# Attention loops turned across the change of head, and the residual row added inside the expert loop

## The diff under test

The attention loops now run over tiles 1 to 8 of a head, where tile 8 is the first tile of the next head, on all engines; tile 0 of the first head goes ahead of the loop, and the last head stands outside it. The loops of ScalarE, VectorE and TensorE are all rewritten so; the diff shows ScalarE's and TensorE's of the first attention and TensorE's of the second. In routing, each first-pick slot also gets `root`, the root of the token's mean square, which is zero in the table for second picks. The expert loop keeps `slot_x * root`, which is x1, and adds it to the weighed rows. The last stage then only adds the two gathered rows. A gather waits until the rows of the slot that it overwrites have been kept. The second expert's gate and up loads wait for the first gather. Two small activations load ScalarE's tables ahead of their use.

```diff
...
+                if m == 1:
+                    sp.wait_ge(in_slots[0], 16)
...
+                    pool.wait_ge(s["dve_x1"], i * 2 + (m + 1 + 2 * TT))
...
-            def probabilities(h, end):
-
-                for q in range(TT):
-                    if q >= 1:
-                        act.wait_ge(s["pe_pv"], h * TT + q)
-                    act.wait_ge(s["pe_t"], h * 3 * TT + 3 * q + 2)
-                    act.activation(probT[:, 4:8, :], bank(7), ACT.Copy).then_inc(s["act_pt"], 1)
-                    if q + 1 < TT or not end:
-                        exponentials(h, q + 1)
-
-                act.wait_ge(s["pe_pv"], h * TT + TT)
+            def probabilities(h, q):
+
+                if q >= 1:
+                    act.wait_ge(s["pe_pv"], h * TT + q)
+                act.wait_ge(s["pe_t"], h * 3 * TT + 3 * q + 2)
+                act.activation(probT[:, 4:8, :], bank(7), ACT.Copy).then_inc(s["act_pt"], 1)
 
             exponentials(0, 0)
+            probabilities(0, 0)
+            exponentials(0, 1)
             with act.Fori(0, HEADS - 1) as h:
-                probabilities(h, False)
-            probabilities(HEADS - 1, True)
+                for q in range(1, TT + 1):
+                    probabilities(h, q)
+                    exponentials(h, q + 1)
+            for q in range(1, TT):
+                probabilities(HEADS - 1, q)
+                if q + 1 < TT:
+                    exponentials(HEADS - 1, q + 1)
...
+            act.activation(silu[:, 0, 0:1], root[:, 0:1], ACT.Silu)
...
+            act.activation(rstd[:, 8:9], root[:, 0:1], ACT.Sqrt)
...
-            for n in range(2):
-                step(upper_bits(weight_parts[:, n, 0, :], rc[5 + n]))
-                step(dve.tensor_tensor(weight_parts[:, n, 1, :], rc[5 + n], weight_parts[:, n, 0, :], ALU.subtract))
+            for n, value in enumerate((rc[5], rc[6], root)):
+                step(upper_bits(weight_parts[:, n, 0, :], value))
+                step(dve.tensor_tensor(weight_parts[:, n, 1, :], value, weight_parts[:, n, 0, :], ALU.subtract))
...
-            for n in range(2):
+            for n in range(3):
                 for part in range(2):
-                    ins = dve.tensor_tensor(weight_hot[:, n, :, part, :], tile_hot[:, n, :, :],
+                    ins = dve.tensor_tensor(weight_hot[:, n, :, part, :], tile_hot[:, n % 2, :, :],
                                             column(weight_parts[:, n, part, :]).to_broadcast([P, TT, 32]), ALU.mult)
                     ins.then_inc(s["dve_hot"], 1)
...
-            dve.tensor_tensor(weight_t, weight_t, bank(4, 32, 64), ALU.add).then_inc(s["dve_table"], 1)
+            step(dve.tensor_tensor(weight_t, weight_t, bank(4, 32, 64), ALU.add))
+            step(dve.tensor_copy(residual_of, bank(5, 0, 32)))
+            dve.tensor_tensor(residual_of, residual_of, bank(5, 32, 64), ALU.add).then_inc(s["dve_table"], 1)
...
+            def keep_residual(j, m):
+
+                dve.wait_ge(s["pe_x"], j + (1 + FREE))
+                dve.wait_ge(s["dve_y"], j * 2 + (FREE - 2))
+                dve.tensor_scalar(slot_res[:, m, :], slot_x[:, m, :], residual_of[:, bass.ds(j, 1)], None, ALU.mult)\
+                   .then_inc(s["dve_x1"], 1)
+
             def weigh(j, m, stores):
 
                 dve.wait_ge(y_stored[m], stores * 16 + 16)
+                dve.wait_ge(s["dve_x1"], j + (1 + 2 * TT))
                 for half in range(2):
                     dve.wait_ge(s["pe_down"], j * 2 + (half + 1 + FREE))
                     lo = half * 512
-                    dve.scalar_tensor_tensor(out=slot_y[:, m, lo:lo + 512], in0=bank(6 + half),
-                                             scalar=weight_t[:, bass.ds(j, 1)], in1=res_gate2[:, lo:lo + 512],
-                                             op0=ALU.mult, op1=ALU.mult).then_inc(s["dve_y"], 1)
+                    step(dve.scalar_tensor_tensor(out=slot_y[:, m, lo:lo + 512], in0=bank(6 + half),
+                                                  scalar=weight_t[:, bass.ds(j, 1)], in1=res_gate2[:, lo:lo + 512],
+                                                  op0=ALU.mult, op1=ALU.mult))
+                    dve.tensor_tensor(slot_y[:, m, lo:lo + 512], slot_y[:, m, lo:lo + 512], slot_res[:, m, lo:lo + 512], ALU.add)\
+                       .then_inc(s["dve_y"], 1)
 
             modulate(0, 0)
+            keep_residual(0, 0)
             multiply(0, 0)
             modulate(1, 1)
+            keep_residual(1, 1)
             hidden_out(0, 0)
             with dve.Fori(0, pairs - 1) as i:
+                step.enter(i, 4)
                 for m in range(2):
                     multiply(i * 2 + (m + 1), 1 - m)
                     modulate(i * 2 + (m + 2), m)
                     weigh(i * 2 + m, m, i)
                     hidden_out(i * 2 + (m + 1), 1 - m)
+                    keep_residual(i * 2 + (m + 2), m)
+            step.leave(pairs - 1, 4)
...
-                step(dve.tensor_tensor(x1[:, i, :], x1[:, i, :], parts[:, i % 4, 0, :], ALU.add))
-                dve.tensor_tensor(x1[:, i, :], x1[:, i, :], parts[:, i % 4, 1, :], ALU.add).then_inc(s["dve_moe"], 1)
+                dve.tensor_tensor(x1[:, i, :], parts[:, i % 4, 0, :], parts[:, i % 4, 1, :], ALU.add).then_inc(s["dve_moe"], 1)
...
-            def attend(h, end):
-
-                for q in range(TT):
-                    if q + 1 < TT or not end:
-                        scores(h, q + 1)
-                    if q >= 1:
-                        values(h, q - 1)
-
-                    pe.wait_ge(s["act_p"], h * TT + q + 1)
-                    for r in range(3):
-                        if r == 0 and q >= 1:
-                            pe.wait_ge(s["dve_pt"], h * 2 * TT + 2 * q)
-                        elif r == 1 and q >= 1:
-
-                            pe.wait_ge(s["dve_o"], h * TT + q)
-                        elif r == 2:
-                            pe.wait_ge(s["dve_pt"], h * 2 * TT + 2 * q + 1)
-                        for i in range(4 * r, min(4 * r + 4, AT)):
-                            last = pe.transpose(bank(6 + r % 2, (i % 4) * P, (i % 4) * P + P),
-                                                prob[:, q % 2, i * P:i * P + P], ident[:, :])
-                        last.then_inc(s["pe_t"], 1)
-                values(h, TT - 1)
-
-                pe.wait_ge(s["dve_o"], h * TT + TT)
+            def turn_probabilities(h, q, first):
+
+                pe.wait_ge(s["act_p"], h * TT + q + 1)
+                for r in range(3):
+                    if r == 0 and not first:
+                        pe.wait_ge(s["dve_pt"], h * 2 * TT + 2 * q)
+                    elif r == 1 and not first:
+
+                        pe.wait_ge(s["dve_o"], h * TT + q)
+                    elif r == 2:
+                        pe.wait_ge(s["dve_pt"], h * 2 * TT + 2 * q + 1)
+                    for i in range(4 * r, min(4 * r + 4, AT)):
+                        last = pe.transpose(bank(6 + r % 2, (i % 4) * P, (i % 4) * P + P),
+                                            prob[:, q % 2, i * P:i * P + P], ident[:, :])
+                    last.then_inc(s["pe_t"], 1)
 
             scores(0, 0)
+            scores(0, 1)
+            turn_probabilities(0, 0, True)
             with pe.Fori(0, HEADS - 1) as h:
-                attend(h, False)
-            attend(HEADS - 1, True)
+                for q in range(1, TT + 1):
+                    scores(h, q + 1)
+                    values(h, q - 1)
+                    turn_probabilities(h, q, False)
+            for q in range(1, TT):
+                if q + 1 < TT:
+                    scores(HEADS - 1, q + 1)
+                values(HEADS - 1, q - 1)
+                turn_probabilities(HEADS - 1, q, False)
+            values(HEADS - 1, TT - 1)
+            pe.wait_ge(s["dve_o"], HEADS * TT)
...
+            near_scores(0, 1)
+            turn_near(0, 0)
             with pe.Fori(0, HEADS - 1) as h:
-                near_attend(h, False)
-            near_attend(HEADS - 1, True)
+                for q in range(1, TT + 1):
+                    near_scores(h, q + 1)
+                    near_values(h, q - 1)
+                    turn_near(h, q)
+            for q in range(1, TT):
+                if q + 1 < TT:
+                    near_scores(HEADS - 1, q + 1)
+                near_values(HEADS - 1, q - 1)
+                turn_near(HEADS - 1, q)
+            near_values(HEADS - 1, TT - 1)
+            pe.wait_ge(s["dve_no"], HEADS * TT + FREE)
...
+            pe.wait_ge(s["dve_hot"], 9)
+            for t in range(TT):
+                last = mm(bank(5, 0, 64), row_hot[:, 0, t, :], weight_hot[:, 2, t, :, :].rearrange("p a b -> p (a b)"),
+                          t == 0, t == TT - 1)
...
```

More of the change, by code:

```diff
@@ L272, in hybrid_flow_backbone @@
         bias_part, bias_sum = cut(arena, 14848, KT, 20), cut(arena, 15008, 20)
-        weight_parts = cut(arena, 15028, 2, 2, TT)
+        weight_parts = cut(arena, 15028, 3, 2, TT)
```

(126 more changed lines are left out.)

## The computation

```python
def blocked_attention(q, k, v, scale):   # 4 heads, 1024 queries, 1280 keys
    p = softmax(q @ k.T * scale);  return p @ v

def hier_moe(h, ...):                    # group softmax, top 1; expert softmax, top 2
    for gi in range(MOE_GROUPS):
        a = einsum('td,edf->tef', h, w_gate[sl])
        u = einsum('td,edf->tef', h, w_up[sl])
        act = silu(a) * u * weights[:, gi, :, None]
        out = out + einsum('tef,efd->td', act, w_down[sl])
    return out

x = x + gt1 * m_lat                      # token mixers; this sum is x1 in the kernel
h_lat = modulate(rmsnorm(x, norm2_g), sh2, sc2)
x = x + gt2 * hier_moe(h_lat, ...)
return rmsnorm(x, final_norm_g)
```

## Baseline

| | |
|---|---|
| median of 3 runs | 1893.87 us (1893.29 to 1897.8) |
| profiled execution, its own time | 1892.69 us |
| its span in the profile | 1890.8 us |
| granted TensorE clock, mean | 0.973 |
| PE busy | 1733.2 us, 92% |
| DVE busy | 785.6 us, 42% |
| ACT busy | 408.3 us, 22% |
| POOL busy | 155.6 us, 8% |

### Its profile

The page is one execution under the profiler, slowest core; times in us unless marked ns, Lnnn a source line. Parts: engine busy times, 40 slices in busy tenths (PEclk is TensorE's granted clock), DMA queues, the critical chain, the costliest instruction groups (busy, mean ns, idle before and its releaser), DMA issues. The chain is left out here.

```text
span 1890.8 us, 20569 instructions
## 1 busy us (share of the span) xinstructions
PE 1733.2 (92%) x7213; PEld 1166.7 (62%) x7213; DVE 785.6 (42%) x1416; ACT 408.3 (22%) x763; POOL 155.6 (8%) x238
## 2 busy tenths in 40 slices
PE   6899989998899999999899999999999989999990
PEld 2354647445576665677778888888877754444440
DVE  4862333434445442237741223333333452333336
ACT  2320000201332321015431211222220212111112
POOL 2600000000000000014410000000000001100003
PEclk9999999999899999999999999999999989999995
DMA  7330242462100000220011212121114448999977
GB/s 289 111 134 10 102 156 67 154 229 82 53 1 0 0 1 1 89 56 0 0 50 42 56 42 55 42 55 42 42 57 168 168 151 287 362 370 367 366 258 270
DMA packets 143019, 226.25 MB, mean 120 GB/s; under 512 B 10551, under 2 KB 105232, under 8 KB 140785
## 3 DMA queue, kind: packets, MB, share of 16 engines
q1 hardware_dynamic: 132249, 189.65, 29.4%
q0 software_dynamic: 5760, 20.97, 3.2%
q10 hardware_dynamic: 4952, 14.85, 2.0%
HBM read 204.49 MB, written 29.36 MB: 124 GB/s over the span
## 5 line engine op out<-in xcount | busy, mean ns | idle before, releaser
L1677 PE MATMUL psum<-arena 128*128 (+5 forms) x1594 | 281.4, 332 | 19.0 <-ACT arena L819 3.8
L1677 PE MATMUL psum<-normed_parts,arena_parts 128*128 128x512 f32 x768 | 279.7, 391 | 0.0
L1677 PEld LDWEIGHTS psum<-arena 128*128 128x128 f32 (+2 forms) x1594 | 212.1, 186 | 86.5 <-issue 65.4
L1677 PE MATMUL psum<-ring_parts,arena_parts 128*128 128x512 f32 x608 | 237.7, 391 | 0.0
L1677 PE MATMUL psum<-ring,branches 128*128 128x512 f32 x512 | 225.9, 596 | 2.8 <-ACT branches L927 1.7
L1677 PE MATMUL psum<-normed_parts,ring_parts 128*128 128x512 f32 x512 | 199.6, 390 | 0.0
L1677 PE MATMUL psum<-normed,ring 128*128 128x512 f32 (+1 forms) x416 | 172.5, 576 | 4.4 <-ACT branches L792 2.2
L1677 PEld LDWEIGHTS psum<-ring,branches 128*128 128x128 f32 x512 | 96.0, 191 | 114.4 <-issue 114.3
L1677 PEld LDWEIGHTS psum<-normed_parts,arena_parts 128*128 128x128 f32 x768 | 144.1, 188 | 31.4
L1677 PEld LDWEIGHTS psum<-normed,ring 128*128 128x128 f32 x416 | 78.8, 190 | 97.3 <-issue 90.9
L1677 PEld LDWEIGHTS psum<-ring_parts,arena_parts 128*128 128x128 f32 x608 | 114.5, 188 | 24.7
(11 more groups left out here) (318 smaller groups left out, 1991.4 us busy)
## 6 DMA issues: line engine op xcount, KB each, us to landing
ring<-in_moe_w_gate_dram SPq DMA_DIRECT2D x24, 1024.0 KB, 7.4
ring<-in_moe_w_up_dram SPq DMA_DIRECT2D x24, 1024.0 KB, 12.4
arena<-in_moe_w_down_dram SPq DMA_DIRECT2D x24, 1024.0 KB, 11.1
ring<-in_ada_w_dram SPq DMA_DIRECT2D x11, 2048.0 KB, 11.3
ring<-in_w_in_dram SPq DMA_DIRECT2D x32, 512.0 KB, 4.0
expert_rows<-branches ACTq DMA_DIRECT2D x24, 512.0 KB, 7.3
ring<-in_forward_basis_dram SPq DMA_DIRECT2D x4, 2048.0 KB, 7.2
ring<-in_inverse_basis_dram SPq DMA_DIRECT2D x4, 2048.0 KB, 7.3
```

Of the source, the lines that this page charges most:

```text
L1677: return pe.matmul(dst, lhsT, rhs, start=first, stop=last)
```

## Expected

TensorE was taken to bound both attention loops and the expert loop, VectorE the last stage. Terms 9.3 + 5 + 0.5 - 0.7 + 7.5 gave 21.6 us gained, so 1872 us, range 1865 to 1881.

## Timing with the edit

The edit saved 0.82% of the run time.

The changed kernel took 1879.36 us (median of 4 runs, 1877.55 to 1879.84) against 1893.58 us before; the ratio is 0.9918 with a 95% interval of 0.9901 to 0.9935. That is 14.2 us faster. The forecast was 1872 us, with a range of 1865 to 1881.

A forecast was written before the change was run, and what follows sets the result against it.

The forecast's parts named there:

- First attention, forecast 9.3 us: First attention loop: a change of head costs 3.6 us; interleaving neighbouring heads gives about 3.1 back at each of three.
- Second attention, forecast 5 us: Second attention loop: 1.7 us estimated at each change of head, cut to 5 us because VectorE is nearly as busy.
- Start of the experts, forecast 0.5 us gained: Start of the expert stage: SiLU table loaded ahead against new routing products, about 0.5 us gained in sum.
- The terms that were named, 1.3 back and about 1 lost: Start of the expert stage: SiLU table loaded ahead gives about 1.3 us back; new routing products add about 1 us.
- the earlier gather: Start of the expert stage: first gather lands sooner, but TensorE waits only 0.63 us for it, behind keep-awake products.
- Expert loop, forecast no change: Expert loop: slot tile stays at 11.40 us, all TensorE; VectorE's three added operations, about 2.2 us, fit its idle time.
- The strongest case against: Expert loop: added VectorE operations or the waiting gather delay each of 24 slot tiles 1.2 us, ending at 1901; slower 0.04.
- End of the loop, forecast 0.7 us lost: Behind the expert loop's last slot tile: 0.7 us more.
- Last stage, forecast 7.5 us: Last stage, VectorE-bound: additions save 9.8 us, square-root table load 1.3; gathers and stores may then limit, so 7.5 counted.

## Review

### Why the prediction was right in direction and counted too much

The forecast was 21.6 us of gain. The time fell by 14.2 us, from 1893.58 to 1879.36 us, and by 16.0 when the same kernel was run again. The main cause is the drain of TensorE at each change of head in the two attention loops, which is gone. With the attention loops turned alone, and nothing else changed, the kernel took 1881.48 us against 1893.32, a gain of 11.8 us. The second cause is the last stage, where one addition for each token tile is gone. With the other part of the change alone (the residual row added in the expert loop, the last stage's addition gone, the tables loaded ahead) the kernel took 1888.22 us, 5.1 less. Both mechanisms were forecast; what was off were sizes. The gains were counted too large in the first attention and in the last stage, and the losses too small in the routing and at the end of the loop.

*First attention, forecast 9.3 us.* The forecast took the cost of a change of head as a head's 51.50 us less eight tiles at 5.99, 3.6 us, and counted 3.1 of it. A head takes 48.64 us now, so 2.86 came back at that change of head, and 2.67 and 2.81 at the others; the last head is 0.4 us longer. The turn of the loop itself still costs one step of 6.43 us where other steps take 5.99 to 6.1. The stage as a whole is 7.9 us shorter. The projections behind it are 1.6 us longer in that profile, since their first products ran at a granted clock of 0.66 (1.00 before). With the second expert's loads issued at once it was the entry of the attention instead that was slower by as much, and both stages together are 6.3 us shorter than before with the whole change and 6.2 in that kernel. The mechanism was right, and the term was too large by 1.4 us in the stage and by 3.0 with what stands behind it.

*Second attention, forecast 5 us.* It gave 4.5. This came near as a sum by luck, as two errors cancelled: the changes of head gave more (6.9 us in three, where 1.7 each was estimated) and the last head lost 2.4. The forecast did not look at the splitting of the first mixer's output for later products, which the change moves between two tiles of the last head. TensorE waits 3.34 us there in place of 2.26, and the transposes and products behind the wait ran longer at a low clock (0.58 granted over 6 us).

*Start of the experts, forecast 0.5 us gained.* The terms that were named, 1.3 back and about 1 lost, make 0.3. The stage gave 0.2, as two larger terms that cancel. The routing's added products were mis-sized. With the residual's work and without the turned loops this stretch was 2.1 us longer than before: VectorE handed over the first products 0.4 us later, and eight more products took 2.0 us where 1 was counted. At the full clock eight of them took 1.06 us before, and they take 1.89 now, at a granted clock of 0.50. With the whole change the stretch is 2.5 us longer; over its products the granted clock was 0.55, and it was 0.76 before. Then 2.7 us came back: the SiLU table load is out of the way (1.0), and the second expert's products ran at full clock in 7.13 us in place of 8.82 (1.7), which the forecast did not have. That the earlier gather would be hidden behind the products that only keep TensorE's clock up was right. Without these products the rows came 3.5 us sooner, at half the clock, and the time was the same within 0.1 us. With the second expert's loads issued at once, the gathers issued there took 6.7 us to land (median) in place of 4.8, and the stretch up to the first rows kept its length to 0.02 us.

The 1.28 us load of ScalarE's table is in the trace of before ahead of the first SiLU and of the last stage's first square root, and after the change stands in idle time. The Trainium skill, in ScalarE: Activation LUTs, section What ACT_TABLE_LOAD costs, gives about 1283 ns for the load, and the trace agrees with its 1.28 us. The same section adds about 1380 ns of drain to every switch to a different set. Here the trace decides otherwise: after the change the square root's load starts 0.02 us behind the activation ahead of it (1822.54 + 0.38 to 1822.94), and the next activation 0.02 us behind the load (1824.24).

*Expert loop, forecast no change.* Right: a slot tile takes 11.40 us with and without the added operations of VectorE, though these are 2.1 us more for each tile (0.74 and twice 0.69) and a gather now waits for the rows of the slot to be kept. The strongest case against, 1.2 us more for every slot tile, did not come about.

*End of the loop, forecast 0.7 us lost.* It lost 1.5. The forecast counted the addition behind the last product (0.69 us) and missed that the two additions of the tile before also stand ahead of VectorE's copy for the last down products, for which TensorE waits 1.88 us in place of 1.14.

*Last stage, forecast 7.5 us.* It gave 5.2 in the first profile and 6.3 in that of the same kernel run again. The forecast named the new limit, gathers and output stores together, but gave it too little. Eight additions and the table load are 11.1 us, of which it left 3.6 to the new limit, and 5.9 and 4.8 went. VectorE's waits for gathered rows behind the second tile are 4.2 us of the first of these, and 1.7 is the longer wait for the second tile's rows. With an eighth of the output written, the tiles came every 3.01 us, no wait for gathered rows was left behind the first two tiles, and the stage took 28.0 us in place of 33.8 (39.0 before); about 1.0 of this is the sooner landing of the last, shorter store. So the stores cause the waits behind the second tile. The wait for the second tile's rows was 1.65 us even so, and no run tells what sets it. With all of the output written VectorE waits 3.02 us for one tile's rows and 0.66 and 0.49 for its neighbours'. The Trainium skill, in DMA: Bandwidth & Descriptors, section Issuing engines are not separate DMA queues, states that transfers started by the scalar, sync or GpSimd engine run on the same 16 DMA engines and interleave. The run with short stores agrees: the stores come from SyncE's queue and the gathers from GpSimd's, and behind the second tile the gathered rows came without a wait when the stores were cut.

*Why the parts do not add up.* The attention loops alone gave 11.8 us, the other part alone 5.1, 16.9 in sum; both together gave 14.2, and 16.0 when run again. So the medians put the shortfall only between 0.9 and 2.7 us. The traces place 1.7 us of it in one stretch: from the start of the routing to the third slot tile the kernel took 49.98 us before, 48.91 and 49.18 with one part, and 49.78 with both (49.77 when run again). Before, the second expert's products fell into a stretch of low clock (8.82 us). With either part they run in 7.13, so that gain is there once. Why the dip is gone was argued and not tested: with the turned loops alone nothing behind them differs but the time at which it runs, and the kernel before has a single trace.

Left open: the first attention begins 1.1 us later in the profile after than in that before. With the very same kernel run again, it began 0.2 us later still. In the kernels that have the old attention loops the start is at 518.6 to 518.7 us, in those with the new it lies between 519.2 and 521.0, and the change alters no work ahead of it. No run tells apart what moves it.

### What to carry to other kernels

A loop that drains at its turn can cost more than the share of busy time suggests: here TensorE was busy for 92% of the span, and each change of head in the first attention gave back 2.7 to 2.9 us. Read the period of the turn and that of the inner step, and let the body run across the turn; the turn itself then still costs something, here 0.3 to 0.4 us. Look at what else stands at the loop's ends, since work placed there moves to another point of the pipeline.

An operation moved from a bound stage into the idle time of another was free in the steady state here and paid at the last turn (1.5 us). Before counting the whole of what the bound stage is rid of, ask what limit comes next there. Of the last stage's possible 11.1 us, 4.8 to 5.9 went to waits for gathered rows.

### What the runs showed of the hardware

The granted clock tied stages to one another that share no edit. The same 16 products of the second expert took 8.82 us in the kernel before and 7.13 with either part of the change, and one of the parts, the turned attention loops, left the expert stage's code as it was. The stretch of the routing's products and the keep-awake products behind them was granted 0.55 with the whole change and 0.76 before. Eight products of the routing took 1.06 us at the full clock and 1.89 at 0.50. Waking TensorE by products that only keep it busy gave neither gain nor loss at one place: without them the next work began 3.5 us sooner and ran at 0.50 until it had lost the same time.
